# A hybrid decoder trunk layer on eight cores: order of the modulation weights, number of weight slots, and the matmul shape of three blocks of the up projection

## The diff under test

Late modulation group 4 moves from before the second set of projections to behind the key projection of the window branch (T_KW), groups 5 to 8 go behind the next four projections, and 9 to 11 behind the last; TensorE multiplies groups 5 to 9 among the projections and only 10 and 11 in the attention steps. Six buffers of the earlier stages become further slot homes from given slots on (twelve pieces; each has its own events to wait for), so that 21 slots circulate once slot 86 is reached. Mq, mo and T_KW are projected ahead of the compressed scores on the pages. The late groups' sums are read by VectorE in attention step 4 in place of the step behind the last, and GpSimd's broadcasts of them are split. In the up projection the blocks k = 1, 4 and 6 of 8 are one 128x128 matmul in place of two halves.

```diff
-ORDER = [...] + [("in", t) for t in IN_FIRST] + [("ada", 4)] + [("in", t) for t in IN_SECOND]
-ORDER += [("ada", c) for c in range(5, NADA)] + [("out", k) for k in OUT_ORDER]
+ADA_AFTER = {T_KW: [4], T_KS: [5], T_MV: [6], T_MV + 1: [7], T_VS: [8], T_VW: [9, 10, 11]}
+for _t in IN_FIRST + IN_SECOND:
+    ORDER += [("in", _t)] + [("ada", c) for c in ADA_AFTER.get(_t, ())]
+ORDER += [("out", k) for k in OUT_ORDER]
...
+NEW_HOMES = {36: "rows", 48: "compressed", 56: "keys", 57: "decay", 60: "weights", 61: "values", 62: "squares", 74: "gates", 83: "mask",
+             84: "selected", 85: "selected_too", 86: "windows"}
+HOME, PREV = [], []
+_free = deque((i, None) for i in range(RING))
+for _r in range(NSLOT - len(EARLY)):
+    _home, _before = (NEW_HOMES[_r], None) if _r in NEW_HOMES else _free.popleft()
+    HOME.append(_home)
+    PREV.append(_before)
+    _free.append((_home, _r))
...
-        ADA_STEP = {0: 5, 1: 6, 2: 7, 3: 8, 4: 9, 5: 10, 6: 11}
+        late = [modw[:, 0, P * (1 + c % 2):P * (2 + c % 2)] for c in range(NADA)]
+        ADA_STEP = {0: 10, 1: 11}
+        WHOLE = (1, 4, 6)
...
+            home_free = {"rows": [(rows_ready, 1)], "keys": [(wj_ready, 4)], "decay": [(wj_ready, 4)], "weights": [(num_done, 1)],
+                         "values": [(num_done, 1)], "squares": [(num_done, 1)], "gates": [(new_done, 1)],
+                         "compressed": [(kv_out, 16), (poolp_ready, 1)], "mask": [(mx_ready, 10)], "selected": [(spT_done, 1)],
+                         "selected_too": [(spT_done, 1)], "windows": [(qk_done, 2 * NP), (new_done, 1), (kv_out, 16)]}
...
                 r = PLACE[g]
+                if PREV[r] is not None:
+                    sp.wait_ge(slot_done, PREV[r] + 1)
+                elif r >= RING:
+                    for done, n in home_free[HOME[r]]:
+                        sp.wait_ge(done, n)
                 if r >= RING:
-                    sp.wait_ge(slot_done, r - RING + 1)
-                sp.dma_start(raw[:, r % RING, :, :], wst[g].rearrange("p (k n) -> p k n", k=KD)).then_inc(landed[r % RING], 16)
+                    sp.wait_ge(landed[r % RING], 16 * (r // RING))
+                sp.dma_start(home[HOME[r]], wst[g].rearrange("p (k n) -> p k n", k=KD)).then_inc(landed[r % RING], 16)
...
             own_tiles([T_PU, T_PU + 1])
+            pe.wait_ge(pu_read, 1)
+            own_tiles([T_MQ, T_MQ + 1, T_MO, T_MO + 1])
+            fm_tile(T_KW)
             wait_pages(pe)
...
             products(4)
             pe.wait_ge(cmp_copied, 1)
             mm(ps[0:NH, 7, 0:2 * NSEG], join[:, :], cmp4, start=True, stop=True).then_inc(cmpA_done, 1)
-            pe.wait_ge(pu_read, 1)
-            own_tiles([T_MQ, T_MQ + 1, T_MO, T_MO + 1])
-            folds(4)
-            fm_tile(T_KW)
...
             fm_tile(T_KS)
+            products(5)
...
             mlstm_scores(1)
+            products(6)
             v_tile(T_MV + 1, 1)
...
             slc_scores(1)
+            products(7)
             v_tile(T_VS, 2)
...
+            products(8)
             v_tile(T_VW, 3)
             slc_scores(3)
+            products(9)
...
-                            for c in hr:
+                            for c in (slice(0, P),) if k in WHOLE else hr:
                                 last = mm(ps[c, UP_BANK[n % 4], at:at + XN], chunk(item, k)[:, c], h2p[:, k, 0:XN], start=(k == 0), stop=(k == KD - 1))
...
+                elif k == 4:
+                    late_mods()
...
-                elif k == NP + 1:
-                    dve.wait_ge(ada_folded, NADA)
-                    V.tensor_tensor(mod[:, 16:48, :], ps[:, 4, B4_MOD + 32:B4_MOD + 96].rearrange("p (t n) -> p t n", n=2),
...
```

More of the change, by code:

```diff
@@ L8 @@
+from collections import deque
 from contextlib import ExitStack
@@ L72 @@
 OUT_ORDER = (6, 7, 4, 5, 0, 1, 2, 3)
-ORDER = [("ada", 0), ("in", T_G), ("ada", 1), ("in", T_KC), ("ada", 2), ("in", T_VC), ("ada", 3)] + [("in", t) for t in IN_FIRST] + [("ada", 4)] + [("in", t) for t in IN_SECOND]
-ORDER += [("ada", c) for c in range(5, NADA)] + [("out", k) for k in OUT_ORDER]
+ORDER = [("ada", 0), ("in", T_G), ("ada", 1), ("in", T_KC), ("ada", 2), ("in", T_VC), ("ada", 3)]
+ADA_AFTER = {T_KW: [4], T_KS: [5], T_MV: [6], T_MV + 1: [7], T_VS: [8], T_VW: [9, 10, 11]}
+for _t in IN_FIRST + IN_SECOND:
+    ORDER += [("in", _t)] + [("ada", c) for c in ADA_AFTER.get(_t, ())]
+ORDER += [("out", k) for k in OUT_ORDER]
 ORDER += [("up", t) for j in range(FC) for t in (j, FC + j)] + [("down", m) for m in range(KD)]
@@ L254, in trunk_kernel, with eight @@
                       T_VC: vn[:, :, :].rearrange("p i (a n) -> p (i a) n", a=2)}
+        def eight(buf, at=0):
+            return buf[:, at:at + KD * P].rearrange("p (k n) -> p k n", k=KD)
+        fmf = fm[:, :, :].rearrange("p t n -> p (t n)")
+        home = {i: raw[:, i, :, :] for i in range(RING)}
+        home.update({"rows": eight(mbuf, 4 * S), "mask": eight(mbuf), "selected": eight(xbuf), "selected_too": eight(xbuf, KD * P),
+                     "keys": early_home[T_G], "decay": early_home[T_KC], "weights": eight(wbuf),
+                     "values": eight(vm[:, :, :, :].rearrange("p i h d -> p (i h d)")), "squares": eight(sq[:, :, :].rearrange("p a n -> p (a n)")),
+                     "gates": eight(fmf), "compressed": eight(fmf, FM[T_KC] * T), "windows": eight(fmf, FM[T_KS] * T)})
         early_landed = {t: sem(f"early_landed{t}") for t in EARLY}
@@ L300, in trunk_kernel @@
         down_done, x2_sum, sq3_ready, ms3_done, root3_ready, y_ready = (sem(n) for n in ("down_done", "x2_sum", "sq3_ready", "ms3_done", "root3_ready", "y_ready"))
-        out_done, y_out, dve_step, act_step = sem("out_done"), sem("y_out"), sem("dve_step"), sem("act_step")
+        out_done, kv_out, y_out, dve_step, act_step = sem("out_done"), sem("kv_out"), sem("y_out"), sem("dve_step"), sem("act_step")
         def slot_of(item, j=0):
@@ L310, in chunk @@
                 return early_home[EARLY_SLOT[c // KD]][:, c % KD, :]
-            return raw[:, PLACE[c // KD] % RING, c % KD, :]
+            return home[HOME[PLACE[c // KD]]][:, c % KD, :]
         def wait_slot(eng, g):
@@ L333, in trunk_kernel @@
         UPS = FC // 2
-        ADA_STEP = {0: 5, 1: 6, 2: 7, 3: 8, 4: 9, 5: 10, 6: 11}
+        late = [modw[:, 0, P * (1 + c % 2):P * (2 + c % 2)] for c in range(NADA)]
+        ADA_STEP = {0: 10, 1: 11}
         OUT_BANK = (4, 6)
         UP_BANK = (2, 3, 5, 6)
+        WHOLE = (1, 4, 6)
         GATES_AT = 260
-        PAIR = {T_KC: (2, 3), T_VC: (1, 5), T_MK: (2, 3), T_MK + 1: (0, 1), T_KS: (2, 6), T_KW: (0, 1)}
+        PAIR = {T_KC: (2, 3), T_VC: (1, 5), T_MK: (2, 3), T_MK + 1: (0, 1), T_KS: (2, 3), T_KW: (0, 1)}
         V_BANK = {T_MV: 2, T_MV + 1: 0, T_VS: 1, T_VW: 2}
@@ L369, in _ @@
             sp.wait_ge(y_out, 16 * 2)
-            sp.wait_ge(out_done, 16 * 13)
+            sp.wait_ge(out_done, 16 * 12)
+            sp.wait_ge(kv_out, 16)
         @block.gpsimd
@@ L430, in _ @@
             pool.wait_ge(in_read, ROTATION.index(T_KS) + 1)
-            pool.dma_start(o_kv, fm[:, 3:7, S - OWN:T]).then_inc(out_done, 16)
+            pool.dma_start(o_kv, fm[:, 3:7, S - OWN:T]).then_inc(kv_out, 16)
             pool.wait_ge(vrow_read, 1)
@@ L444, in _ @@
             pool.dma_start(o_spool, zs[:, :, 1:16]).then_inc(out_done, 16)
-            pool.wait_ge(state_ready, 1)
-            pool.dma_start(o_sC, cnew[:, :, :]).then_inc(out_done, 16)
-            pool.dma_start(o_sm, srow[:, 12:16]).then_inc(out_done, 16)
             pool.wait_ge(mod2_ready, 1)
-            pool.wait_ge(spv_done, 1)
-            for a, t in enumerate((16, 32, 24, 40)):
+            for a, t in enumerate((16, 32, 24)):
                 src = ab[:, :, :] if t == 32 else mod[:, t:t + KD, :]
@@ L455, in _ @@
             last.then_inc(mats_ready, 1)
+            pool.wait_ge(state_ready, 1)
+            pool.dma_start(o_sC, cnew[:, :, :]).then_inc(out_done, 16)
+            pool.dma_start(o_sm, srow[:, 12:16]).then_inc(out_done, 16)
+            pool.wait_ge(spv_done, 1)
+            V.tensor_copy(gate2[:, :, 0:NQ], mod[:, 40:48, 0:1].broadcast_to([P, KD, NQ]))
+            V.tensor_copy(gate2[:, :, NQ], mod[:, 40:48, 1]).then_inc(mats_ready, 1)
             pool.wait_ge(f_ready, UPS)
@@ L471, in products @@
                     pe.wait_ge(q_read, 1)
+                elif c == 5:
+                    pe.wait_ge(rT_read, 1)
                 if c >= 4:
@@ L491, in folds @@
                     t = ADA_TILES[c][0]
-                    mm(ps[:, 4, B4_MOD + 2 * t:B4_MOD + 2 * t + 8].rearrange("p (j n) -> p j n", j=4), modw[:, c % 2, 0:P],
+                    mm(ps[:, 4, B4_MOD + 2 * t:B4_MOD + 2 * t + 8].rearrange("p (j n) -> p j n", j=4), late[c],
                        ident.rearrange("p (j n) -> p j n", j=4)[:, :, 0:2], start=True, stop=True).then_inc(ada_folded, 1)
@@ L521, in fm_tile @@
                 if t == T_KS:
-                    pe.wait_ge(rT_read, 1)
+                    pe.wait_ge(kn_read, 2)
```

(31 more changed lines are left out.)

## The computation

```python
mod = jax.nn.silu(c) @ ada_w + ada_b                    # 1024 -> 6144, the adaLN modulation ("ada")
sh1, sc1, gt1, sh2, sc2, gt2 = split(mod, 6)
h = rmsnorm(x, g1) * (1 + sc1) + sh1
nq, nkv, ng, mqkv, mif, mo, pu = split_cols(h @ w_in)   # the projections ("in")
# NSA attention (compressed, top-k selected, window), mLSTM (4 heads), pool mixer
mix = jnp.concatenate([o_nsa, o_m, o_p], axis=-1) @ w_out            # "out"
x = x + gt1 * mix
h2 = rmsnorm(x, g2) * (1 + sc2) + sh2
f, ffn_state = conv_ffn(h2, ffn_prev, w_up, conv_w, conv_b, w_down)  # "up", silu(a) * b, "down"
x = x + gt2 * f                                         # then the final RMSNorm
```

## Baseline

| | us |
|---|---|
| device time, median of 3 runs | 369.65 |
| lowest and highest | 369.43, 376.74 |
| profiled execution, its own time | 366.57 |
| span in the trace, slowest core (core 0) | 364.6 |
| spans of the eight cores | 345.5 to 364.6 |
| PE / DVE / ACT / POOL busy, core 0 | 279.4 / 147.1 / 70.2 / 43.6 |
| moved by DMA | 85.45 MB, mean 234 GB/s |

### Profiler output for the unedited kernel

The page is one execution under the profiler, slowest core; times in us unless marked ns, Lnnn a source line. Parts: engine busy times, 40 slices in busy tenths (PEclk is TensorE's granted clock), DMA queues, the critical chain, the costliest instruction groups (busy, mean ns, idle before and its releaser), DMA issues.

```text
span 364.6 us, 10646 instructions; the slowest of 8 cores (345.5 to 364.6 us)
## 1 busy us (share of the span) xinstructions
PE 279.4 (77%) x4771; PEld 245.5 (67%) x4771; DVE 147.1 (40%) x511; ACT 70.2 (19%) x176; POOL 43.6 (12%) x66
## 2 busy tenths in 40 slices
PE   0075879999199999999997898649666686976982
PEld 0034667788088789789576786649666686876872
DVE  1052220664071353431449850253665474650102
ACT  1053220421001210210442851020000000120000
POOL 2000034224440000060500001200000000010000
PEclk9996989999799899999899999888988875868666
DMA  7999759895819411132489999987999999999921
GB/s 196 309 337 344 231 156 310 279 286 187 297 39 298 187 58 59 59 79 83 136 215 293 344 339 362 261 280 194 305 334 338 323 292 295 272 324 252 312 79 29
DMA packets 25005, 85.45 MB, mean 234 GB/s; under 512 B 4228, under 2 KB 4420, under 8 KB 24960
## 3 DMA queue, kind: packets, MB, share of 16 engines
q1 hardware_dynamic: 22512, 78.06, 67.7%
q0 software_dynamic: 2448, 6.72, 6.1%
HBM read 83.52 MB, written 1.25 MB: 233 GB/s over the span
## 4 chain that ended last, share of the span: by engine, by line
PE 59%; DMA 24%; issue 10%; ACT 2%; SPq 2%; DVE 2%; DVEq 0%; POOLq 0%
PE ps L911 15%; DMA pbuf<-in_cache,pidx 14%; DMA raw<-in_weights 10%; PE ps L542 8%; PE ps L929 8%; PE ps L527 4%; PE ps L477 4%; PE ps L860 3%; PE ps L760 1%; PE ps L746 1%; PE ps L554 1%; SPq L357 1%; PE ps L619 1%; PE ps L483 1%; PE ps L677 1%
## 5 line engine op out<-in xcount | busy, mean ns | idle before, releaser
L911 PE MATMUL ps<-lbuf,raw 128*64 128x68 f32 x1408 | 55.0, 252 | 19.5 <-issue 17.7
L911 PEld LDWEIGHTS ps<-lbuf,raw 128*64 128x64 f32 x1408 | 53.7, 165 | 20.7 <-issue 20.7
L929 PE MATMUL ps<-pbuf,raw 128*64 128x68 f32 x704 | 29.6, 263 | 8.1 <-issue 8.1
L929 PEld LDWEIGHTS ps<-pbuf,raw 128*64 128x64 f32 x704 | 29.0, 175 | 8.7 <-issue 8.7
L527 PE MATMUL ps<-hbuf,raw 128*128 128x257 f32 (+1 forms) x128 | 30.5, 398 | 0.0
L542 PEld LDWEIGHTS ps<-raw,hbuf 128*128 128x128 f32 x256 | 28.9, 192 | 1.8 <-issue 1.6
L542 PE MATMUL ps<-raw,hbuf 128*128 128x128 f32 x256 | 29.6, 276 | 0.5 <-ACT fm L956 0.5
L527 PEld LDWEIGHTS ps<-hbuf,raw 128*128 128x128 f32 x128 | 25.1, 198 | 4.0
L396 POOL DMA_INDIRECT pbuf<-in_cache,pidx x16 | 15.9, 993 | 60.1 <-DMA pbuf<-in_cache,pidx 30.8
L483 PE MATMUL ps<-raw,sc 128*32 128x128 f32 x256 | 11.5, 330 | 14.2 <-DMA raw<-in_weights 14.2
L477 PE MATMUL ps<-raw,sc 128*32 128x128 f32 x512 | 16.7, 280 | 4.4 <-DMA raw<-in_weights 4.1
(11 more groups left out here) (388 smaller groups left out, 438.3 us busy)
## 6 DMA issues: line engine op xcount, KB each, us to landing
raw<-in_weights SPq DMA_DIRECT2D x140, 512.0 KB, 9.0
xbuf<-in_xT SPq DMA_DIRECT2D x4, 513.0 KB, 9.0
mbuf<-in_mask POOLq DMA_DIRECT2D x1, 528.0 KB, 7.1
kN<-in_weights SPq DMA_DIRECT2D x1, 512.0 KB, 16.4
dt<-in_weights SPq DMA_DIRECT2D x1, 512.0 KB, 18.8
vn<-in_weights SPq DMA_DIRECT2D x1, 512.0 KB, 13.5
par<-in_params SPq DMA_DIRECT2D x1, 492.0 KB, 3.3
plc<-in_place POOLq DMA_DIRECT2D x1, 285.5 KB, 6.7
```

Source lines behind the costliest of these rows:

```text
L911: last = mm(ps[c, UP_BANK[n % 4], at:at + XN], chunk(item, k)[:, c], h2p[:, k, 0:XN], start=(k == 0), stop=(k == KD - 1))
L929: last = mm(ps[c, DOWN_BANK[m], 0:XN], chunk(item, j)[:, c], f[:, j, 0:XN], start=(j == js[0] and j < FC - 2 and not (m == 1 and j == 0)), ...
```

## Forecast, written ahead of the run

It saw the kernel swing between TensorE full with DMA queues nearly idle and the reverse, and moved traffic between them. Gains 6 + 4 + 3 + 22 less 7 made 28 us: 369.65 to 342 us, 8 in 10 between 331 and 357.

## Measured

Run time went up by 26.7%.

| | us |
|---|---|
| changed kernel, median | 468.37 (465.05 to 482.70, 10 runs) |
| kernel before, same chips, median | 371.68 (368.05 to 383.58, 10 runs) |
| ratio | 1.267, 95% interval 1.260 to 1.275 |
| profiled execution, its own time | 467.28 |
| span of its slowest core (core 4) | 465.1, clock 0.757 |

The change makes the kernel 27% slower. Windows and chains of waits are those of the slowest core of each run (core 4 in the changed kernel, core 0 before), where no other core is named.

A forecast was written before the change was run, and what follows sets the result against it.

The forecast's parts named there:

- The whole blocks in up I count as nothing: half the instructions, each about twice as long: In up: three of eight blocks as single full matmuls change nothing, half the instructions at about twice the length; 0 us.
- The gap at the pages, of whose 8.1 us the prediction took back 6: At the pages: mq, mo and window keys, their weights landed, fill TensorE's 8.1 us wait; 6 us taken back.
- The waits for weights in the attention steps and out, 4.1 and 2.8 us, which were to go: In the attention steps and out: weight waits of 4.1 and 2.8 us go, entered in the sum as 4 and 3.
- New waits there for lack of products, put at 5 us: In the attention steps: five products that filled TensorE while VectorE made the softmax are lost; 5 us of new waits.
- The 2 us counted for less work behind the compressed scores: Between the compressed scores and what follows from them: less work for TensorE, a loss of 2 us.
- 13 back, 7 lost: Ahead of up: gains of 6, 4 and 3 us against losses of 5 and 2 us.
- The idle of 27.6 us in up and down, of which 22 were to come back: In up and down: idle read as late weights; twelve more slots, loaded before up, and steadier supply recover 22 us.
- The strongest way to the other side that I named: Up and down bound by falling clock or HBM rate, attention stalling on VectorE: 371 us; within 2% 0.08, slower 0.04.

## Afterwards

### Why the prediction was wrong

It said 342 us, faster by 7.5%; the kernel took 468 us, slower by 27%.

**The step that failed: "The whole blocks in up I count as nothing: half the instructions, each about twice as long".** It is the main cause. The change made three of every eight blocks of up's weights one 128x128 matmul in place of two 128x64 halves. With every block of up as two halves again and all else as changed, the kernel took 385.7 us instead of 468.4; with the three whole blocks alone in the kernel before, 453.2 us instead of 369.3. Up took 159.25 us in both kernels that had them, and 72 us without. Three things work together in it. The prices of the second and third are taken at the lower clock, so they are parts of the same 159 us and not to be added to the first:

1. The clock. Up begins after a pause for the norm, with the granted clock at 0.50 (1.2 GHz). With halves alone it rises (mean 0.88 over up with the new stream, 0.81 in the kernel before). In the kernel before it also falls after waits for weights inside up, and the halves bring it back within some 3 us (0.50 to 1.00 after a wait of 3.3 us). With three whole blocks in eight it stayed at 0.50 for 159 us, though the trace shows TensorE busy in every microsecond, and rose some 3 us after down, all halves, began. When the whole blocks set in halfway through up, the cores split: four kept 1.00 and did the same 654 instructions in 52.8 us, and four, whose clock fell after a last wait for weights, stayed at 0.50 and took 87.7 to 88.8 us. By the first rate (81 ns an instruction) all 1144 instructions of up would take 92 us at the full clock; by this estimate 67 of the 87 us of loss would not be there at 1.00, and some 20 us would. By a like estimate the lower clock alone would cost nothing in up: halves took 1.5 us for the eight blocks of a tile at 0.50, so 44 tiles would take 66 us, less than the 72.6 us of up before, in which the DMA queues were 94% busy. The loss needs both, the shapes and the clock that they don't raise. The Trainium skill says in "TensorE: Matmul & The Clock Gate", Part 1, that the throttled state is the default and activity releases it. This case agrees for the stream of halves; for the stream with whole blocks it differs, as 159 us shown as 100% busy did not release it, and the measurement decides. The same stream did keep the clock where it had it.
2. The change of shape. With the three whole blocks side by side, so with 2 changes in a tile instead of 6, up took 123.85 us instead of 159.25: 0.20 us for each change, at the lower clock. The Trainium skill says in "TensorEngine Tiling (Array Packing)", Key Properties, that a change of tiling mode drains TensorE; the runs bear out that a change costs and give its price; the drain itself no run here shows.
3. The whole block itself. With all blocks whole and no change of shape inside up it still took 150.4 us, 0.43 us a block at the lower clock, against 0.19 us for a pair of halves in a stream of halves at that clock. So half the instructions were each not twice but about four and a half times as long (0.214 against 0.047 us). The prediction gave no row for "about twice as long". The trace of before had two, both at the full clock, a piece of the projections and one of up:

```profile
141.15 7.34 PE ps L542 x64
...
282.86 4.00 PE ps L911 x128
```

The second is 0.125 us for a block's four instructions of halves; the first, full-shape matmuls with 128 columns, is 0.23 us for a block's two. Only when scaled by the columns, 68 of 128, does 0.23 become the 0.12 us that the prediction needed. Unscaled it warns of up to 0.1 us more for each whole block, 14 us in all (an estimate). With all blocks whole the weight loads show busy for 20.0 of 20 us, which fits a price that doesn't shrink with the columns; no run isolates it.

**Not foreseen: a slot home that waits for a store.** The change gave slot 48 of the weight stream a home in a buffer that is free only when the kv rows have been stored, and that store stood on GpSimd's queue behind a value product whose buffer VectorE released only at 165 us; it was issued at 170 us and took 7.4 us. SyncE, in order, waited 37.2 us for it, and TensorE 18.8 us for the slot. Behind that wait the clock was 0.50 for 6 us, so the next projection took 10.3 us instead of 7.3. With the store issued earlier on the queue the wait fell to 3.8 us, up began 24 us sooner and the kernel, with up all halves, took 361.7 us instead of 385.7. The prediction has no term for the wait for a new home, and so none for where in its queue the event is raised that frees it.

**The gap at the pages, of whose 8.1 us the prediction took back 6: none came back.** Mq, mo and the window keys were to fill the wait for the last pages. They reuse the bank of the pool projections, whose reader waited for the convolution state's load, queued behind the last page. TensorE waited 14.6 us for that reader, against 8.1 for the pages before. The weights had landed, as predicted; the bank had not come free. Moving that load ahead of the last pages left a wait of 9.7 us, as it took 8.9 us to land among them; the lowest time still fell by 7 us, from 360.9 to 353.8, so the gap is on the path.

**The waits for weights in the attention steps and out, 4.1 and 2.8 us, which were to go: right for the waits.** The changed kernel has no wait for weights in the attention steps, and 1.5 us in out, which is gone too once the store stands earlier.

**New waits there for lack of products, put at 5 us: the mechanism was right, the size too small.** TensorE waited 4.2 us once for ScalarE's exponentials and 8.4 us in all in these steps (7.2 us with the store in its place). It also ran at a lower clock there, 0.84 on average against 0.97 before, which the prediction left out: the same group of 32 matmuls of a step (softmax weights times a diagonal) took up to 2.6 us where it had taken 1.4. The 2 us counted for less work behind the compressed scores are not seen as such; the wait there grew from 0.9 to 1.7 us. So the gains ahead of up did not arrive: by the prediction's terms up would begin 6 us sooner (13 back, 7 lost), and with halves and with the store in its place it began 5.7 us later than before.

**The idle of 27.6 us in up and down, of which 22 were to come back: the mechanism was right, the size was not, and the place was another.** It can be seen only where up is all halves and slot 48 isn't late. There up took 72.3 us, no less than the 72.6 before, with DMA as busy in it (mean share 0.95 against 0.94); the lead of the slots came out in down, 23.7 us instead of 37.5. That is 14 us, not 22. In the kernel as changed, down gained 15 us, because up was so slow that all its weights had landed.

Together: without the whole blocks and with the store in its place the rest of the change is a gain of about 2% (lowest times 360.9 and 367.2 us), and 3.6% with the convolution state's load earlier as well (353.8 us), not 7.5%. The strongest way to the other side that I named, the clock falling under denser work, had the right unit and the wrong cause: what kept the clock down was the stream with whole blocks, with fewer instructions and not more.

What stays open: which property of the mixed or whole stream keeps the clock from rising was not isolated. A projection of full 128x128 blocks with 128 columns, not 68, did lift it in the changed kernel: in the first one after the long wait the clock was 0.50 until 188 us and 0.95 to 1.00 from there on. So it isn't the full shape alone. Nor is it shown why one core lost its clock behind a wait of 1.9 us while others kept it behind 2.3 and 2.7 us.

### What to carry to other kernels

A matmul of 128x128 weights is no free substitute for two halves, at least with 68 columns as here: price both at the same clock from rows of the same number of columns, count the changes of shape, and look at the granted clock and not only at the busy share, as a stream can show 100% busy and stay at 1.2 GHz for 159 us. Mix shapes least of all in the stage that follows a pause, where the clock must first rise. When a buffer gets a second life, follow the event that frees it through the queue of the engine that raises it, and when work is moved into a gap, check its output bank as well as its inputs.

### What the hardware showed that was not expected

The same 654 instructions, with no wait for weights on any core, ran at either clock, core by core, for as long as the stream lasted: 0.081 us an instruction at 1.00 and 0.134 at 0.50, after waits of 2.7 and 3.0 us. In the one profiled execution of that kernel each core kept to the end the level that it had some microseconds after the last wait; four of eight had fallen by then, and by their spans four and six in the two other executions. And a 44 KB load of GpSimd's queue took 8.9 us to land when it was issued between page loads, against 2.7 us behind the last one in the changed kernel and 4.7 us behind it with the kv store earlier.
